# The front stage's second block of x: loaded behind the modulation's and K's weights, squared behind the first K products

## The chip, the cores and the metric

The kernel runs on one Trainium2 chip, the same program on each of its 8 cores. Each core has five engines that run their own instruction streams and meet on semaphores: TensorE (matmuls, PE in the profile), VectorE (DVE), ScalarE (ACT), GpSimd (POOL) and SyncE (SP), which here issues nearly all DMAs. The metric is the device time of the slowest core in microseconds. The kernel before took 949.69 us, the median of 3 runs (949.47 to 950.75).

## The reference

One layer of a hybrid backbone: latent tokens `x` (2048 x 1024) and context tokens (256 x 1024) go through a modulated RMSNorm and one input projection, and its columns feed attention and a bidirectional state-space scan. What the front stage computes of it:

```python
mod_l = jax.nn.silu(c) @ ada_w + ada_b
mod_c = jax.nn.silu(c_ctx) @ ada_w + ada_b
h_l = rms_norm(x_lat, norm_g) * (1 + sc_l) + sh_l
h_c = rms_norm(x_ctx, norm_g) * (1 + sc_c) + sh_c
p_l = h_l @ w_in
...
k_l = axial_rope(rms_norm(k_l.reshape(bsz, L, N_KV_HEADS, HEAD_DIM), k_norm_g))
```

`rms_norm` divides each token by the root of the mean of its 1024 squares. Everything behind the projection of K, V and dt (queries, gates, convolution, scan, attention, output projection, residual, final norm) belongs to later stages that the change does not touch.

## The kernel before

Each core projects all 2304 tokens (context first) to K, V and dt, and later its own share of the rest. x is held transposed, channels on the partitions: `x_low` has 8 groups of 128 channels. The tokens are cut into five blocks: block 0 has the 256 context tokens, blocks 1 to 4 have 512 each; a tile is 128 tokens, so block 0 has tiles 0 and 1, block 1 tiles 2 to 5, block 2 begins with tile 6.

For each block, in this order: ScalarE squares x (`squares`, line 471); the squares are summed over all channels on TensorE against a matrix of ones; ScalarE takes the root (`token_rms`, line 481); VectorE the reciprocal (`token_rstd`, line 691); GpSimd multiplies channel groups 0 to 5 by it and VectorE groups 6 and 7 (`scale_x`, lines 626 and 697); ScalarE applies the modulation's scale and shift (`modulate`, line 503) and rounds to the high part of h (line 517); VectorE subtracts for the low part (`split_h`, line 706). Then TensorE makes K and V of each tile from 24 matmuls each (`products`, lines 384 to 386: high x high, high x low, low x high).

Blocks 0 and 1 are summed by `add_squares` (line 325), 8 matmuls, one per channel group, on two slots of squares that ScalarE refills as TensorE frees them. From block 2 on, GpSimd adds the eight groups first (`add_over_channels`, line 645), and one matmul, `add_whole` (line 334), sums over the partitions. `add_whole(2)` stands behind V's products of tile 2.

The modulation vector needs 8 MB of `ada_w`, in four chunks: `mod_chunk(n)` on TensorE (line 345), `copy_row(n)` on ScalarE (line 491), `turn_row(n)` on TensorE (line 353), and last VectorE builds shift and scale (lines 719 to 724). `wk_hi`, `wk_lo` are K's weights split on VectorE (lines 91 and 93), `wv_hi`, `wv_lo` V's with the columns of dt (lines 730 to 736).

After a tile's products ScalarE's `take(n)` squares K for the head norm (line 560), copies it out (565, 567) and copies V and dt (574); VectorE's `total(n)` (744) and `rotate(n)` (751 to 770) normalise and rotate K; `turn_tile` (405) transposes it.

The order on each engine is the order of the program. On SP's queue the loads are: x of block 0, one chunk of `ada_w`, x of block 1, three chunks, K's weights, V's weights, x of block 2, dt's columns, small vectors (the bias of dt, the gains of K's norm with their broadcasts), the rope tables of blocks 0 and 1, x of blocks 3 and 4. `first_w` shares its memory with the two slots of squares, so its load waits for the sixteenth `add_squares` matmul. GpSimd's order is: scale block 0, scale block 1, scale the rope tables by the gains (line 634), the sums of block 2 on channel groups 1 to 3, dt of tile 0, the sums on groups 4 to 7, dt of tile 1, scale block 2.

## Time and profile before

| | us |
|---|---|
| median of 3 runs | 949.69 (949.47 to 950.75) |
| the profiled execution | 952.34 |
| span of its slowest core, from the first instruction to the last | 950.5 |
| spans of the eight cores | 932.2 to 950.5 |
| TensorE busy on that core | 841.7 (89%) |
| VectorE busy | 661.2 (70%) |
| GpSimd busy | 426.8 (45%) |
| ScalarE busy | 389.8 (41%) |

Times in rows are microseconds from the core's first instruction. A row of the timeline has start, duration, engine, line, operation, output and inputs, shape, the number of merged instructions, and in square brackets the idle time before it with what ended it. A row of the stretches has each engine's busy time with its instructions, TensorE's granted clock as a share of full speed, the busy share of the DMA engines and what they moved. "acc" is the bank of K's products, "staging" holds weights and later squares of block 2.

### The profile page before, as it was taken

What the parts mean: (1) busy time and instruction counts of PE and PEld (TensorE: products, weight loads), DVE (VectorE), ACT (ScalarE), POOL (GpSimd) and SP (SyncE); (2) the same over time, 40 slices, a digit from 0 to 9 for tenths busy, and PEclk for the clock granted to TensorE, in tenths of its full rate; (3) what the DMA queues carried; (4) which work ended last, traced back from release to release, by engine and by line L of the source; (5) the groups of instructions that cost most, each with busy time, mean ns of one, the idle gap of its engine ahead of it and who ended that gap; (6) DMA issues with size and microseconds to landing.
All of it is one profiled execution on the core that took longest, in us unless ns stands there. A gap on an engine that the chain in (4) does not pass through costs nothing. (4 is left out here: it accounts for less than half of the span.)

```text
span 950.5 us, 12216 instructions; the slowest of 8 cores (932.2 to 950.5 us)
## 1 busy us (share of the span) xinstructions
PE 841.7 (89%) x4585; PEld 631.4 (66%) x4585; DVE 661.2 (70%) x814; ACT 389.8 (41%) x698; POOL 426.8 (45%) x290
## 2 busy tenths in 40 slices
PE   4876898989999999999998879985999999999596
PEld 1375888978888787888788769772443443344385
DVE  1365999854578668866697698767667666776773
ACT  2392775424333133331333444531334433455431
POOL 0407785101255254435457645413246544578350
PEclk9987899999999999999999989975687888999798
DMA  8955123632313332233314795675136314000201
GB/s 268 307 158 177 51 62 95 172 117 71 66 37 64 78 73 58 48 78 73 83 36 112 214 259 135 152 162 151 40 114 138 105 66 132 12 12 7 89 1 44
DMA packets 110373, 97.88 MB, mean 103 GB/s; under 512 B 8649, under 2 KB 95721, under 8 KB 109291
## 3 DMA queue, kind: packets, MB, share of 16 engines
q1 hardware_dynamic: 103220, 91.21, 35.9%
q10 hardware_dynamic: 7095, 5.90, 1.9%
q8 instruction: 36, 0.59, 0.3%
q14 instruction: 22, 0.18, 0.1%
HBM read 82.11 MB, written 14.98 MB: 102 GB/s over the span
## 5 line engine op out<-in xcount | busy, mean ns | idle before, releaser
L1839 DVE SCALAR_TENSOR_TENSOR cm_y<-cm_cells,cols,cm_y 128x1036 f32<-128x1036 f32 (+1 forms) x80 | 147.6, 1845 | 2.8
L2558 ACT ACTIVATE at_prob<-at_ps_s 128x512 f32<-128x512 f32 x144 | 80.7, 596 | 121.9 <-PE at_ps_s L2449 121.1
L2602 DVE TENSOR_REDUCE at_top<-at_ps_max 128x2 f32<-128x1024 f32 (+1 forms) x80 | 85.5, 1113 | 58.7 <-PE at_ps_max L2469 58.1
L2405 POOL TENSOR_TENSOR at_sum_pool<-at_sum_pool,at_prob 128x1024 f32<-128x1024 f32 x32 | 77.4, 2419 | 76.6 <-ACT at_prob L2558 75.3
L824 PE MATMUL acc<-h_hi,cm_w_hi 128*128 128x512 f32 (+2 forms) x280 | 103.7, 370 | 3.1 <-POOL cm_w_lo L1745 3.1
L826 PE MATMUL acc<-h_hi,cm_w_lo 128*128 128x512 f32 (+2 forms) x280 | 101.5, 362 | 0.0
L825 PE MATMUL acc<-h_lo,cm_w_hi 128*128 128x512 f32 (+2 forms) x280 | 101.4, 362 | 0.0
L2496 PE MATMUL at_ps_o<-at_prob,at_v 128*64 128x512 f32 x288 | 86.9, 687 | 0.0
L1958 DVE TENSOR_TENSOR cm_xw<-cm_turn,far_cols 128x512 f32<-128x512 f32 (+1 forms) x48 | 25.2, 551 | 65.3 <-PE cm_turn L1211 48.9
L2449 PE MATMUL at_ps_s<-at_q,at_k_hi 128*128 128x512 f32 x144 | 70.1, 486 | 0.0
L2449 PEld LDWEIGHTS at_ps_s<-at_q,at_k_hi 128*128 128x128 f32 x144 | 30.1, 209 | 59.6 <-ACT at_prob L2558 37.3
L1502 ACT ACTIVATE cm_cells<-acc 128x512 f32<-128x512 f32 (+1 forms) x34 | 18.8, 556 | 121.4 <-PE acc L826 107.1
L626 POOL TENSOR_TENSOR x_low<-x_low,fr_rstd 128x512 f32<-128x512 f32 (+1 forms) x30 | 42.0, 1432 | 50.2 <-DVE fr_rstd L691 50.2
L2449 PE MATMUL at_ps_s<-at_q_shift,at_k_lo 128*128 128x512 f32 x144 | 61.9, 430 | 0.0
L824 PEld LDWEIGHTS acc<-h_hi,cm_w_hi 128*128 128x128 f32 x280 | 52.8, 189 | 11.0 <-POOL cm_w_lo L1745 3.5
L826 PEld LDWEIGHTS acc<-h_hi,cm_w_lo 128*128 128x128 f32 x280 | 52.8, 188 | 8.4
L825 PEld LDWEIGHTS acc<-h_lo,cm_w_hi 128*128 128x128 f32 x280 | 52.9, 189 | 7.6
L824 PE MATMUL cm_acc<-h_hi,cm_w_hi 128*128 128x512 f32 (+2 forms) x144 | 53.0, 368 | 4.8 <-DVEq L2043 3.7
L1745 POOL TENSOR_TENSOR cm_w_lo<-first_w,cm_w_hi 128x1024 fp32r<-128x1024 f32 x16 | 41.6, 2597 | 29.8 <-ACT cm_w_hi L1487 29.8
L2469 PE MATMUL at_ps_max<-at_k_hi,at_q 64*128 64x512 f32 (+1 forms) x80 | 37.3, 532 | 18.5 <-DVE at_top L2602 15.5
L826 PE MATMUL cm_acc<-h_hi,cm_w_lo 128*128 128x512 f32 (+2 forms) x144 | 51.9, 360 | 0.0
L825 PE MATMUL cm_acc<-h_lo,cm_w_hi 128*128 128x512 f32 (+2 forms) x144 | 51.8, 360 | 0.0
(298 smaller groups left out, 2299.3 us busy)
## 6 DMA issues: line engine op xcount, KB each, us to landing
first_w<-in_w_in_dram SPq DMA_DIRECT2D x18, 512.0 KB, 6.5
staging<-in_ada_w_dram SPq DMA_DIRECT2D x4, 2048.0 KB, 24.6
x_low<-in_x_t_dram SPq DMA_DIRECT2D x4, 2048.0 KB, 20.0
ou_early_raw<-in_w_out_dram SPq DMA_DIRECT2D x16, 512.0 KB, 7.6
ow_w_raw<-in_w_in_dram SPq DMA_DIRECT2D x10, 512.0 KB, 6.6
at_k_hi<-k_t SPq DMA_DIRECT2D x8, 576.0 KB, 10.6
fr_ada_gate<-in_ada_w_dram SPq DMA_DIRECT2D x8, 512.0 KB, 4.4
cm_w_raw<-cs_rows SPq DMA_DIRECT2D x16, 256.0 KB, 8.5
```

The costliest lines, as they stand in the source:

```text
L626: pool.tensor_tensor(x_part(g, k), x_part(g, k), rstd[:, g % 2, 0:BLOCKS[g][1]], ALU.mult).then_inc(x_scaled_pool, 1)
L824: pe.matmul(bank, w_hi[:, k], h_hi[:, k, tok:tok + width], start=(k == 0), stop=False)
L825: pe.matmul(bank, w_hi[:, k], h_lo[:, k, tok:tok + width], start=False, stop=False)
L826: last = pe.matmul(bank, w_lo[:, k], h_hi[:, k, tok:tok + width], start=False, stop=(k == KD - 1))
L1745: pool.tensor_tensor(w_lo_at[lo_slot[i]], w_raw_at[raw_slot[i]], w_hi_at[hi_slot[i]].bitcast(F32), ALU.subtract).then_inc(lo_by_pool, 1)
L1839: dve.scalar_tensor_tensor(out, src[:, k:k + width], tap, out, ALU.mult, ALU.add).then_inc(done, 1)
L2405: pool.tensor_tensor(sum_pool[:], left, pair_of(st.m, q).rearrange("p t c -> p (t c)"), ALU.add).then_inc(pool_added, 1)
L2449: last = pe.matmul(bank, k[:, u * P:(u + 1) * P], x.rearrange("p r t -> p (r t)"), start=first, stop=not first)
L2469: last = pe.matmul(ps_max[:, to:to + width], heads, k_hi[odd * HEAD_DIM:(odd + 1) * HEAD_DIM, g % HI_SLOTS, key:key + width], start=True, ...
L2496: last = pe.matmul(ps_o[odd * ODD:odd * ODD + HEAD_DIM, :], v[:, first + odd, g * HEAD_DIM:(g + 1) * HEAD_DIM], pair_of(m, first // 2)[:, ...
L2558: act.activation(pair_of(st.m, u // 2)[:, u % 2], ps_s[:, (u % 2) * HEADS_Q:(u % 2 + 1) * HEADS_Q], ACT.Exp).then_inc(exp_done, 1)
L2602: dve.tensor_reduce(top[:, r:r + 2, x:x + 1], pair, AX.X, ALU.max).then_inc(chunk_top, 1)
```

## The change

x of block 1 is loaded behind all four chunks of `ada_w` and K's weights, and the columns of dt ahead of V's weights and x of block 2. TensorE runs `add_squares(1)` behind the K products of tiles 0 and 1 and no longer between chunks 0 and 1. ScalarE copies all four rows of the modulation, modulates block 0, then squares block 1 and takes its root, takes tile 0, and then modulates block 1. VectorE makes the reciprocal and its share of the scaling of block 1, and `total(0)`, behind the splits of block 0 and of the weights. GpSimd's order is the same; its scaling of block 1 waits for the later reciprocal.

```diff
             load_x(0)
-            load_ada(0)
-            load_x(1)
-            for n in range(1, CHUNKS):
+            for n in range(CHUNKS):
                 load_ada(n)
             sync.dma_start(w_raw, w_in[:, :, 0:KW]).then_inc(k_landed, 16)
+            load_x(1)
+            sync.dma_start(dt_w, w_in[:, :, off_dt:off_dt + NH]).then_inc(v_landed, 16)
             sync.dma_start(wv_raw, w_in[:, :, KW:2 * KW]).then_inc(v_landed, 16)
             load_x(2)
-            sync.dma_start(dt_w, w_in[:, :, off_dt:off_dt + NH]).then_inc(v_landed, 16)
...
             mod_chunk(0)
-            add_squares(1, range(KD))
             mod_chunk(1)
...
             for n in range(2):
                 k_products(n)
+            add_squares(1, range(KD))
...
-            copy_row(0)
+            for n in range(CHUNKS):
+                copy_row(n)
+
+            act.wait_ge(vecs_ready, 4)
+            modulate(0, range(KD))
             squares(1, range(KD))
             token_rms(1)
-            for n in range(1, CHUNKS):
-                copy_row(n)
-
-            act.wait_ge(vecs_ready, 4)
-            modulate(0, range(KD))
-            modulate(1, range(4))
-            squares(2, range(4))
-            modulate(1, range(4, KD))
...
+            take(0)
+            modulate(1, range(4))
+            squares(2, range(4))
+            modulate(1, range(4, KD))
             for n in range(TILES + 3):
...
-                if n < TILES:
+                if 1 <= n < TILES:
                     take(n)
...
-            for g in range(2):
-                token_rstd(g)
-                scale_x(g)
+            token_rstd(0)
+            scale_x(0)
...
-            split_h(1, range(KD))
...
+            token_rstd(1)
+            scale_x(1)
+            total(0)
+            split_h(1, range(KD))
...
-                    total(n)
+                    if n:
+                        total(n)
```

## Rows read from the trace of the kernel before

**Rows 1.** Spans and mean granted TensorE clock, by core.
```profile
core 0: 945.6 us, clock 0.923
core 1: 950.5 us, clock 0.920
```

**Rows 2.** ScalarE's timeline, end of the front: core 1, then core 0.
```profile
213.09 0.88 ACT L1502 ACTIVATE cm_cells<-acc 128x256 f32<-128x256 f32 x2 [2.90 <-PEq L1371]
...
208.71 0.87 ACT L1502 ACTIVATE cm_cells<-acc 128x256 f32<-128x256 f32 x2 [2.86 <-PEq L1371]
```

**Rows 3.** Stretches of core 1: PE, PEld, DVE, ACT, POOL busy, clock, DMA.
```profile
84.00:88.00 4.00, 4.00 (x13) 2.86 (x14) 1.36 (x1) 2.06 (x7) 0.00 (x0) 0.50 0.01 4
88.00:162.00 74.00, 63.64 (x457) 61.19 (x456) 73.28 (x80) 48.62 (x118) 55.83 (x44) 0.93 0.19 58
162.00:200.00 38.00, 38.00 (x304) 38.00 (x304) 29.76 (x54) 18.44 (x56) 6.68 (x11) 1.00 0.61 170
```

**Rows 4.** VectorE's timeline: five rows of core 1, then two of core 0.
```profile
46.03 1.23 DVE L91 CAST fr_wk_hi<-staging 128x2048 fp32r<-128x2048 f32 x1 [6.90 <-DMA staging<-in_w_in_dram]
...
66.83 0.69 DVE L706 TENSOR_TENSOR h_lo<-x_low,h_hi 128x512 fp32r<-128x512 f32 x1 [0.53 <-ACT h_hi L517]
...
73.52 1.81 DVE L757 TENSOR_TENSOR fr_both<-fr_raw,fr_rope 128x512 f32<-128x512 f32 x1
...
86.64 3.35 DVE L691 RECIPROCAL fr_rstd<-fr_rstd 128x512 f32<-128x512 f32 x1 [8.49 <-ACT fr_rstd L481]
...
96.86 3.45 DVE L706 TENSOR_TENSOR h_lo<-x_low,h_hi 128x512 fp32r<-128x512 f32 x2
...
47.20 1.23 DVE L91 CAST fr_wk_hi<-staging 128x2048 fp32r<-128x2048 f32 x1 [7.15 <-DMA staging<-in_w_in_dram]
...
80.81 3.35 DVE L691 RECIPROCAL fr_rstd<-fr_rstd 128x512 f32<-128x512 f32 x1 [1.26 <-ACT fr_rstd L481]
```

**Rows 5.** TensorE's timeline of core 1.
```profile
25.10 7.52 PE L325 MATMUL fr_ss<-first_w,fr_ones 128*128 128x512 f32 x16 [2.02 <-ACT first_w L471]
...
60.91 0.28 PE L386 MATMUL acc<-fr_wk_hi,h_lo 128*128 128x256 f32 x1
...
83.84 2.05 PE L334 MATMUL fr_ss<-staging,fr_ones 128*128 128x512 f32 x2 [7.88 <-POOL staging L645]
```

**Rows 6.** GpSimd's timeline: four rows of core 1, then two of core 0.
```profile
36.81 8.36 POOL L626 TENSOR_TENSOR x_low<-x_low,fr_rstd 128x512 f32<-128x512 f32 x6 [9.79 <-DVE fr_rstd L691]
71.25 2.28 POOL L634 TENSOR_TENSOR fr_rope<-fr_rope,fr_gains 128x128 f32<-128x128 f32 x4 [26.09 <-DMA fr_rope<-in_rope_dram]
...
78.23 5.46 POOL L645 TENSOR_TENSOR staging<-staging 128x512 f32<-128x512 f32 x4
...
90.08 9.68 POOL L626 TENSOR_TENSOR x_low<-x_low,fr_rstd 128x512 f32<-128x512 f32 x6 [6.17 <-DVE fr_rstd L691]
...
63.36 3.90 POOL L634 TENSOR_TENSOR fr_rope<-fr_rope,fr_gains 128x128 f32<-128x128 f32 x4 [17.29 <-DMA fr_rope<-in_rope_dram]
...
72.52 6.30 POOL L645 TENSOR_TENSOR staging<-staging 128x512 f32<-128x512 f32 x4
```

**Rows 7.** The stretch of core 1 in which the weights land.
```profile
20.00:46.00 26.00, 23.15 (x96) 6.79 (x91) 8.77 (x6) 9.72 (x17) 12.92 (x12) 1.00 0.99 309
```

**Rows 8.** ScalarE's timeline of core 1.
```profile
50.16 1.09 ACT L503 ACTIVATE x_low<-x_low,shift,scale 128x256 f32<-128x256 f32 x2 [1.79 <-DVE scale L724]
...
56.56 1.50 ACT L503 ACTIVATE x_low<-x_low,shift,scale 128x512 f32<-128x512 f32 x2
...
67.41 1.14 ACT L517 ACTIVATE h_hi<-x_low 128x512 fp32r<-128x512 f32 x2
...
91.90 0.82 ACT L503 ACTIVATE x_low<-x_low,shift,scale 128x512 f32<-128x512 f32 x1 [3.92 <-POOL x_low L626]
```

**Rows 9.** TensorE, clock and DMA late: core 4, then core 1.
```profile
700.00:750.00 50.00, 47.65 (x214) 0.97 0.52 144
...
700.00:750.00 50.00, 48.10 (x191) 0.79 0.47 135
```

4 lines of the change are left out of this document (2 added, 2 removed).

## The prediction, made before the kernel was run

> **What bounds the kernel now.** The time is that of the slowest of eight cores, and the cores do not wait for one another, so I first read the spans of the cores [rows 1]: core 1 sets the time with 950.5 us, core 0 stands at 945.6. The change lies in the first fifth of the span, so next I read when a core leaves the front stage, by the first copy of the columns stage: 213.09 us on core 1, 208.71 us on core 0 [rows 2]. What lies behind that is 950.5 - 213.1 = 737.4 us on core 1 and 945.6 - 208.7 = 736.9 us on core 0. The change touches none of it.
>
> Inside the front the busy times by stretch show which engine sets the pace [rows 3]. From 88 to 162 us VectorE is busy 73.28 of 74 us and TensorE 63.64, so VectorE sets it; from 162 to 200 us TensorE is busy 38.00 of 38. Both stretches are rigid: what delays their beginning delays the end of the front by as much. They begin with one instruction, the reciprocal for block 2 (line 691), at 86.64 us on core 1, after 8.49 us in which VectorE sat idle [rows 4]. From there to the end of the front are 213.09 - 86.64 = 126.5 us on core 1, and 208.71 - 80.81 = 127.9 us on core 0 [rows 2, 4]. **So the question is when that reciprocal of block 2 can start.**
>
> Followed backwards: it waits for ScalarE's square root, that for `add_whole(2)` on TensorE at 83.84 us, and that one waited 7.88 us for GpSimd's sums over channels [rows 5]. In GpSimd's timeline [rows 6] those sums (line 645) end at 78.23 + 5.46 = 83.7 us, behind the scaling of the rope table, and in front of that stands an idle stretch of 26.09 us that ended with the landing of the rope table. On core 0 the same table was scaled from 63.36 us and the reciprocal ran at 80.81, 6 us earlier than on core 1 [rows 4, 6]. The bound ahead of the reciprocal is now a landing, and GpSimd is idle before it.
>
> **What the change gains.** x of block 1 (2048 KB) leaves its place ahead of three chunks of the modulation's weights and of K's. From 20 to 46 us the DMA engines are 0.99 busy and move 309 GB/s [rows 7], so each of these lands 2.10 MB / 309 GB/s = 6.8 us sooner. K's weights landed at 46.03 us and the modulation of block 0 began at 50.16 [rows 4, 8]; it moves to 43.4. The K products of tiles 0 and 1, which ended at 60.91 + 0.28 = 61.2 us [rows 5], end at 54.4. This gives nothing by itself, as the reciprocal of block 2 does not wait for the first modulation. The rope table is no earlier: the same bytes stand ahead of it, in another order. The other entries on SP's queue do not decide either. The load of dt's columns moves ahead of wv and x2, and the split of V's weights is off the path on both sides, since V's products now queue behind the squares. The load of `first_w` waits for the sixteenth square sum, now at 61.9, when SP is still issuing the loads of x3 and x4.
>
> **What it costs.** The squares of block 1 leave a gap (TensorE ran them from 25.10 in 7.52 us, while weights were still landing [rows 5]) and become serial work behind K's products:
> 1. TensorE, `add_squares(1)` behind the K products of tile 1: 54.4 + 7.5 = 61.9 us.
> 2. Square root and reciprocal: before, the sums ended at 32.6 and GpSimd began to scale at 36.81 [rows 5, 6], 4.2 us later. So GpSimd begins at 66.1.
> 3. GpSimd's queue in its order: six scalings of block 1, the rope table, three sums, dt, four sums. Short end: 8.36 for the scaling, and from the rope table to the last sum 83.7 - 71.25 = 12.4 us, together 20.8 us. Long end, with VectorE at work beside it: 9.68 (block 2's scaling) and core 0's 72.52 + 6.30 - 63.36 = 15.5 us, together 25.1 us [rows 6]. The sums end at 86.9 to 91.2 instead of 83.7. The landing of the rope table (71.25) is now covered by the scaling, whose end is at 74.5 to 75.8.
> 4. TensorE has its own way to the same point. ScalarE has to modulate block 1, square block 2 and modulate again, which took it 67.41 + 1.14 - 56.56 = 12.0 us [rows 8] with nothing to wait for. Now its first value comes 1.8 us behind GpSimd's start (block 2: scaling from 90.08, modulation at 91.90 [rows 6, 8]), at 67.9, and it follows GpSimd's pace of 1.4 to 1.6 us a channel for the first half: the eighth high part is there at about 82. The split of h behind it takes 0.69 us a piece with GpSimd idle and 1.73 beside it (two in 3.45 us) [rows 4]; the last low part comes at about 84.4. K's products of tile 2 end there, and V's take another 24 matmuls at 38.0 us / 304 [rows 3], 3.0 us, or twice that at half clock. `add_whole(2)` could start at 87.4 to 90.4, about when GpSimd lets it.
> 5. `add_whole(2)` itself took 2.05 us at a granted clock of 0.50 [rows 3, 5], so about 1.0 at full clock; the square root behind it and the hop to VectorE take 86.64 - 85.89 = 0.75 us.
>
> The reciprocal of block 2 starts at 86.9 + 1.0 + 0.75 = 88.7 us at the short end and at 91.2 + 2.05 + 0.75 = 94.0 at the long end. I take the middle, 91.4: TensorE has only 3 us of products in the 13 us in which it follows the modulation of block 1, so half clock at `add_whole(2)` is likely, and VectorE works beside GpSimd for only part of the time. Core 1 loses 91.4 - 86.6 = 4.8 us: 955.3. Core 0 had a lead from its early rope table and loses it, since the scaling of block 1 now ends later than the table lands on either core. Its K weights came 1.2 us later (47.20 against 46.03 [rows 4]), so its reciprocal runs at 92.6, 11.8 us later, and its span is 945.6 + 11.8 = 957.4. That is the slowest core, 6.9 us over the 950.5 of now. The profiled execution took 952.34 us, 1.8 over its span and 2.65 over the median of 949.69; the same 6.9 us on the median give **956.6 us**.
>
> The neighbours on the new path: ScalarE's `take(0)` now stands ahead of the modulation of block 1 and waits for V's products of tile 0 (61.9 + 3.0 = 64.9), before the first scaled channel at 67.9: covered by 3 us. VectorE's rotation of tile 0 has three products of up to 1.81 us beside GpSimd [rows 4]; it now follows ScalarE's `take(1)` at about 85.5 and ends near 90.5, just ahead of the reciprocal that stands behind it on VectorE. That holds the middle value from a third side.
>
> GpSimd beside VectorE has its price in rows (1.73 against 0.69 us for a split of h). The Trainium skill, GPSIMD Engine Reference, section 1. Specifications, says that GpSimd's SBUF interfaces are shared with VectorE and that instructions with two SBUF inputs contend. This speaks against the change, which puts the eight splits of block 1 beside GpSimd's work; by that rule the long end would be the sum, with the reciprocal at 94.0.
>
> **The rivals.**
> - **Half clock earlier.** Without the squares of block 1 TensorE has only one chunk's products to do in each 6.8 us between landings. At 84 us it came out of 7.88 us of idleness at a granted clock of 0.50 [rows 3, 5]. If the squares of block 1 run at half clock they take 7.5 us more, and a late chunk may cost 4: 961 to 968 us. Against it: the gap of 2.02 us before 25.10 did no harm, since 7.52 us for eight sums is the full-clock pace of about 1 us each. The Trainium skill, TensorE: Matmul & The Clock Gate, section What's actually happening, calls the throttled state the default that activity releases, which leans towards this rival.
> - **Only core 1's short end counts.** If core 0's remainder of 736.9 us is a few us shorter in other executions and GpSimd's chain takes 20.8 us, the loss is 88.7 - 86.6 = 2.1 us: 951.8.
> - **Faster.** Core 1 has a stretch late in the kernel at a granted clock of 0.79, from 700 to 750 us, where core 4 has 0.97 [rows 9]; on 50 us this is worth 50 x (1 - 0.79 / 0.97) = 9.3 us. If the new timing of the front brings core 1, and core 0 with it, into the other case, the result is 956.6 - 9.3 = 947.3 us. It decides from the point where both cores change over; nothing in the front's rows ties the two places together.
> - **No change.** TensorE needs only 63.6 of the 74 us behind 88 [rows 3]. If the order there gives way, the delay could vanish at the handover at 162 us: 949.7. Against it, VectorE idles for 0.7 us in that stretch.
>
> **How the numbers follow.** Forecast (reciprocal from 88.7 to 96 us, some 953 to 961) 0.58; half clock earlier 0.12; core 1's short end 0.15; faster 0.07; no change 0.08. The range goes from core 1's short end less 0.8 to the lowest of the clock's case plus 1: 951.0 to 962.0; left out are faster, no change, and some half of the clock's case. 0.2% is 1.9 us, about what a measurement of this kernel can tell from no change. Faster 0.07; within it 0.11 (no change and a fifth of the short end); slower 0.82.
>
> **What the new profile would show.** Right: the modulation of block 0 near 43.4; the squares of block 1 from about 54.4; GpSimd's scaling of block 1 from about 66, with no wait for the rope table behind it; the reciprocal of block 2 at 89 to 94 us on all cores, those with an early table losing most; the front's end 126 to 128 us behind it. Wrong: the first modulation less than 6 us earlier, a reciprocal before 87 us, or a front that ends less than 126 us behind it.

## The result, and the profile after

The changed kernel took 961.89 us, the median of 4 runs (957.24 to 964.82), against 950.22 (949.47 to 951.1, 4 runs) for the kernel before in the same comparison: 11.7 us more, a ratio of 1.0118 (95% interval 1.0076 to 1.016). The forecast was 6.9 us more, 956.6: the sign held, and the size fell short by 4.8 us. The measured 961.89 lies above the 953 to 961 that the prediction gave its own case, and inside the stated range (951.0 to 962.0) by 0.1 us, which is luck: one of the four executions took 964.82. Some executions fall into a slower state, in which one die runs over 1% longer at a lower granted clock or the time lies over 1.5% above the fastest of the kernel; every ratio with an interval below leaves them out, while medians and means are of all executions. The profiled execution took 961.8 us. Its spans and mean granted clocks, two of the eight cores:

```profile
core 1: 947.2 us, clock 0.931
...
core 5: 960.0 us, clock 0.917
```

Core 1, which set the time before [rows 1], is now the fastest; core 5 sets it. So I read core 5, and core 1 beside it.

ScalarE's timeline of core 5: the first modulation of block 0, the root of block 1's sums, the copy of V of tile 0 in `take(0)`, the first modulations of block 1, the last squares of block 2, and the end of the front.

```profile
44.60 1.09 ACT L502 ACTIVATE x_low<-x_low,shift,scale 128x256 f32<-128x256 f32 x2 [1.79 <-DVE scale L722]
...
63.03 0.69 ACT L480 ACTIVATE fr_rstd<-fr_ss,eps 128x512 f32<-128x512 f32 x1 [1.22 <-PE fr_ss L324]
...
66.23 0.41 ACT L569 ACTIVATE own_cols<-fr_v_acc 128x288 f32<-128x288 f32 x1 [1.62 <-PE fr_v_acc L384]
69.03 0.82 ACT L502 ACTIVATE x_low<-x_low,shift,scale 128x512 f32<-128x512 f32 x1 [2.39 <-POOL x_low L625]
...
81.90 2.18 ACT L470 ACTIVATE staging<-x_low 128x512 f32<-128x512 f32 x4
...
222.12 0.88 ACT L1505 ACTIVATE cm_cells<-acc 128x256 f32<-128x256 f32 x2 [2.91 <-PEq L1374]
```

The front ends at 222.12 us, 9.0 behind core 1's 213.09 [rows 2]; the rest of the kernel took 960.0 - 222.1 = 737.9 us, against 737.4 on the slowest core of before. Between the slowest cores of the two profiled executions the span differs by 9.5 us (950.5 to 960.0), and 9.0 of it is the front. On core 5 itself the front grew by 8.2 us and the rest by 11.1. TensorE's timeline of core 5: last chunk of the modulation, squares of block 1, last products of tile 2, `add_whole(2)`.

```profile
35.23 5.30 PE L344 MATMUL acc<-staging,silu_c 128*2 128x512 f32 x16 [2.66 <-DMA staging<-in_ada_w_dram]
...
55.57 7.42 PE L324 MATMUL fr_ss<-first_w,fr_ones 128*128 128x512 f32 x16
...
90.96 0.29 PE L384 MATMUL fr_v_acc<-fr_wv_hi,h_lo 128*128 128x288 f32 x1
91.33 1.10 PE L333 MATMUL fr_ss<-staging,fr_ones 128*128 128x512 f32 x2
```

The squares of block 1, at 25.10 before [rows 5], run at 55.57, behind the K products. V's last product of tile 2 ends at 91.25 us, 0.1 us ahead of `add_whole(2)`. GpSimd's timeline of core 5, unbroken from its first scaling of block 1 to the last sum:

```profile
67.19 9.28 POOL L625 TENSOR_TENSOR x_low<-x_low,fr_rstd 128x512 f32<-128x512 f32 x6 [39.61 <-DVE fr_rstd L690]
76.43 3.14 POOL L633 TENSOR_TENSOR fr_rope<-fr_rope,fr_gains 128x128 f32<-128x128 f32 x4
79.53 5.10 POOL L644 TENSOR_TENSOR staging<-staging 128x512 f32<-128x512 f32 x3
84.59 0.69 POOL L669 TENSOR_TENSOR dt_raw<-own_cols,fr_dt_bias 128x32 f32<-128x32 f32 x1
85.25 5.93 POOL L644 TENSOR_TENSOR staging<-staging 128x512 f32<-128x512 f32 x4
```

The wait for the rope table (26.09 us on core 1 [rows 6]) is gone, and what stands in its place is work: 91.2 - 67.2 = 24.0 us of it. Its last sum ends at 91.18 and V's last product at 91.25, so on this core two branches reach `add_whole(2)` within 0.1 us. VectorE's timeline of core 5, K's weights, splits of h beside GpSimd, and the reciprocal of block 2:

```profile
38.40 1.23 DVE L91 CAST fr_wk_hi<-staging 128x2048 fp32r<-128x2048 f32 x1 [14.14 <-DMA staging<-in_w_in_dram]
...
72.06 5.82 DVE L705 TENSOR_TENSOR h_lo<-x_low,h_hi 128x512 fp32r<-128x512 f32 x4 [2.20 <-ACT h_hi L516]
...
93.19 3.35 DVE L690 RECIPROCAL fr_rstd<-fr_rstd 128x512 f32<-128x512 f32 x1 [3.16 <-ACT fr_rstd L480]
```

All eight cores, in us, read from the same rows of each (the first modulation of block 0; the reciprocal of block 2; the front's end; the span less the front's end):

| core | first mod. before, after | reciprocal before, after | front's end before, after | rest before, after |
|---|---|---|---|---|
| 0 | 52.18, 42.84 | 80.81, 91.23 | 208.71, 219.15 | 736.9, 732.5 |
| 1 | 50.16, 47.60 | 86.64, 96.20 | 213.09, 222.64 | 737.4, 724.6 |
| 2 | 52.23, 47.69 | 86.04, 96.47 | 212.45, 224.44 | 726.2, 730.2 |
| 3 | 51.27, 46.59 | 81.90, 95.33 | 208.39, 223.37 | 726.8, 729.0 |
| 4 | 55.36, 44.29 | 83.82, 92.74 | 211.68, 221.60 | 733.6, 734.8 |
| 5 | 51.08, 44.60 | 85.94, 93.19 | 213.88, 222.12 | 726.8, 737.9 |
| 6 | 52.16, 45.63 | 90.38, 93.95 | 218.32, 222.80 | 727.1, 730.9 |
| 7 | 52.09, 43.92 | 80.89, 92.34 | 208.81, 221.27 | 723.4, 727.8 |
| mean | 52.1, 45.4 | 84.6, 93.9 | 211.9, 222.2 | 729.8, 731.0 |

From the first modulation to the reciprocal it is now 48.3 to 48.8 us on every core; before it was 28.5 to 38.2. The mean span rose by 11.4 us (941.7 to 953.1), 10.3 of it in the front. Core 1's first modulation came only 2.6 us sooner. Its timeline shows where 3.3 us of the gain in landings were lost: 2.7 in TensorE's last chunk, and 0.65 in a turn of a row behind it (1.70 us, 1.05 before).

```profile
36.61 6.27 PE L344 MATMUL acc<-staging,silu_c 128*2 128x512 f32 x16 [2.75 <-DMA staging<-in_ada_w_dram]
...
45.21 1.70 PE L352 MATMUL fr_v_acc<-fr_add_pairs,fr_t_hi 66*128 66x2 f32 x8 [1.35 <-ACT fr_t_hi L490]
```

Stretches of TensorE by core (busy, clock, DMA share, GB/s), core 0, then core 1, across that chunk:

```profile
36.00:40.00 4.00, 3.75 (x22) 1.00 1.01 324
...
36.00:40.00 4.00, 3.39 (x10) 0.50 1.02 311
```

The same chunk in the kernel before, in TensorE's timelines of core 1 and core 4:

```profile
42.48 3.60 PE L345 MATMUL acc<-staging,silu_c 128*2 128x512 f32 x16 [0.83 <-DMA staging<-in_ada_w_dram]
...
46.03 5.26 PE L345 MATMUL acc<-staging,silu_c 128*2 128x512 f32 x16 [3.05 <-DMA staging<-in_ada_w_dram]
```

Ten matmuls in 4 us at a granted 0.50 (1.2 GHz) against 22 at 1.00 (2.4 GHz). The chunk took 3.60 us on cores 0, 4 and 7, and 6.27, 6.48, 6.46, 5.30 and 5.30 on cores 1, 2, 3, 5 and 6. In the kernel before the chunk came some 8 us later; it took 3.60 us on seven cores, and on core 4, behind the longest gap (3.05 us), it ran in part at half clock too, in 5.26.

### The profile page after: what moved, and what is told of

The parts are those of the page before. It is cut to its first block and busy times, and to the rows that moved or that the text cites. A ratio compares the mean times of both kernels' runs of the same rounds, so it can differ in the third digit from the quotient of the medians.

```text
span 960.0 us, 12216 instructions; the slowest of 8 cores (947.2 to 960.0 us)
## 1 busy us (share of the span) xinstructions
PE 850.2 (89%) x4585; PEld 642.3 (67%) x4585; DVE 664.1 (69%) x814; ACT 389.6 (41%) x698; POOL 430.0 (45%) x290
## 5 line engine op out<-in xcount | busy, mean ns | idle before, releaser
L1842 DVE SCALAR_TENSOR_TENSOR cm_y<-cm_cells,cols,cm_y 128x1036 f32<-128x1036 f32 (+1 forms) x80 | 143.3, 1791 | 2.8
L827 PE MATMUL acc<-h_hi,cm_w_hi 128*128 128x512 f32 (+2 forms) x280 | 107.1, 382 | 5.0 <-POOL cm_w_lo L1748 5.0
L828 PE MATMUL acc<-h_lo,cm_w_hi 128*128 128x512 f32 (+2 forms) x280 | 104.8, 374 | 0.0
L829 PE MATMUL acc<-h_hi,cm_w_lo 128*128 128x512 f32 (+2 forms) x280 | 104.7, 374 | 0.0
L2499 PE MATMUL at_ps_o<-at_prob,at_v 128*64 128x512 f32 x288 | 81.2, 646 | 0.0
L2452 PEld LDWEIGHTS at_ps_s<-at_q,at_k_hi 128*128 128x128 f32 x144 | 28.4, 198 | 56.4 <-ACT at_prob L2561 38.4
L827 PEld LDWEIGHTS acc<-h_hi,cm_w_hi 128*128 128x128 f32 x280 | 55.5, 198 | 13.2 <-POOL cm_w_lo L1748 5.5
L829 PEld LDWEIGHTS acc<-h_hi,cm_w_lo 128*128 128x128 f32 x280 | 55.6, 199 | 8.5
L828 PEld LDWEIGHTS acc<-h_lo,cm_w_hi 128*128 128x128 f32 x280 | 55.7, 199 | 7.7
L2452 PE MATMUL at_ps_s<-at_q_shift,at_k_lo 128*128 128x512 f32 x144 | 59.3, 412 | 0.0
L382 PE MATMUL acc<-fr_wk_hi,h_hi 128*128 128x256 f32 x144 | 48.0, 333 | 11.7 <-DVE h_lo L705 11.7
L828 PE MATMUL cm_acc<-h_lo,cm_w_hi 128*128 128x512 f32 (+2 forms) x144 | 53.3, 370 | 0.0
## 6 DMA issues: line engine op xcount, KB each, us to landing
cm_w_raw<-cs_rows SPq DMA_DIRECT2D x16, 256.0 KB, 10.3
```

The costliest lines, as they stand in the source:

```text
L382: pe.matmul(to, h_hi[:, k, tok], hi[:, k], start=(k == 0), stop=False)
L827: pe.matmul(bank, w_hi[:, k], h_hi[:, k, tok:tok + width], start=(k == 0), stop=False)
L828: pe.matmul(bank, w_hi[:, k], h_lo[:, k, tok:tok + width], start=False, stop=False)
L829: last = pe.matmul(bank, w_lo[:, k], h_hi[:, k, tok:tok + width], start=False, stop=(k == KD - 1))
L1842: dve.scalar_tensor_tensor(out, src[:, k:k + width], tap, out, ALU.mult, ALU.add).then_inc(done, 1)
L2452: last = pe.matmul(bank, k[:, u * P:(u + 1) * P], x.rearrange("p r t -> p (r t)"), start=first, stop=not first)
```

## The experiments

These runs come from three chips, on which the kernel before itself ran from 942 to 992 us. So I read each kernel twice: the front's rows in its profiled execution against the 84.6 and 211.9 us above, and the spans of all its executions **at equal clock**. Over 38 executions of the kernel before (304 core spans) a core's span falls by 4.8 us for each 0.01 of its mean granted clock (correlation -0.94); each span is brought to a clock of 0.92 by that slope, and the mean is set against that of the kernel before on the same chip (two standard errors over executions beside it). The last two columns have the mean granted clock and the median time, each beside that of the kernel before.

The column is a guide and not a proof, since a part of the mean clock is a kernel's own doing. In the first comparison's profiled executions the clock from 225 us on is nearly the same (0.932 before, 0.929 after, means over the cores), and over the first 100 us, where TensorE now has more gaps, it fell from 0.913 to 0.855. That is 0.058 x 100 / 950 = 0.006 of the mean clock, by the slope 3 us, which the column takes out although the change brought it. There the four executions of the changed kernel come out at +4.8 at equal clock, against a single execution of the kernel before (the only one with its cores' spans; at equal clock the 17 on one other chip lie between 941.7 and 949.4, and this one at 949.8), where the front grew by 10.3; on a second chip four against seventeen give +9.9 (after_again below).

All runs together:

| kernel | reciprocal, mean | front's end, mean | at equal clock | mean clock, before's | median, before's |
|---|---|---|---|---|---|
| e1_before_delayed | 91.5 | 218.2 (+6.3) | +6.7 ± 2.4 | 0.912, 0.929 | 971.53, 953.14 |
| e2_x_early | 99.8 | 228.4 (+16.5) | +16.4 ± 2.0 | 0.899, 0.929 | 988.33, 953.14 |
| e3_squares_first | 101.3 | 227.7 (+15.8) | +15.8 ± 1.7 | 0.916, 0.929 | 980.30, 953.14 |
| e4_before_small_early | 85.0 | 212.0 (+0.1) | +2.0 ± 1.6 | 0.931, 0.929 | 964.34, 953.14 |
| e5_after_rope_first | 93.5 | 219.6 (+7.7) | +6.3 ± 1.9 | 0.904, 0.922 | 977.62, 960.10 |
| e6_warm | 92.8 | 222.5 (+10.6) | +11.6 ± 2.0 | 0.902, 0.922 | 982.38, 960.10 |
| e7_before_swap_on_chip | 80.9 | 211.7 (-0.2) | -1.4 ± 1.9 | 0.913, 0.922 | 963.64, 960.10 |
| e7_again | 80.4 | 208.7 (-3.2) | +1.2 ± 1.0 | 0.910, 0.921 | 963.29, 959.02 |
| e8_squares_before_k | 93.0 | 222.5 (+10.6) | +9.0 ± 2.1 | 0.891, 0.922 | 990.11, 960.10 |
| e9_all_branches | 92.4 | 218.9 (+7.0) | +8.4 ± 1.8 | 0.912, 0.921 | 977.04, 959.02 |
| after_again | 93.7 | 223.4 (+11.5) | +9.9 ± 1.1 | 0.910, 0.921 | 976.69, 959.02 |
| e10_take_behind | 91.9 | 221.1 (+9.2) | +9.2 ± 1.9 | 0.923, 0.931 | 966.22, 950.48 |

The ratios that the text below does not give are 1.0386 (1.0194 to 1.0577) for e6, and 1.0194 (0.9941 to 1.0446) for e7_before_swap_on_chip and 1.0192 (0.9937 to 1.0448) for e9, which do not rule out no change. The ratio of e3, 1.0334, rests on one of its six executions, and e4, e5, e8 and e10 have none, so their times rest on the column at equal clock.

**Is the front rigid behind the reciprocal?** The kernel before, with seven products of GpSimd's own put ahead of its sums:

```diff
             scale_rope(1)
+            pool.wait_ge(ident_landed, 16)
+            pool.wait_ge(wv_split, 2)
+            for i in range(7):
+                if i:
+                    pool.wait_ge(padded, i)
+                pool.tensor_tensor(pad, bcast(keep["ident"][:], [(0, 4), (1, P)]), bcast(keep["ident"][:], [(0, 4), (1, P)]), ALU.mult).then_inc(padded, 1)
             squares_of_next(0)
```

> The kernel before, with seven more GpSimd products of 128x512 between the scaling of the rope tables and the sums of block 2 (some 1.35 us each, 9.5 us together); nothing else of the change. Theory A (the loss is the later reciprocal of block 2, and all that follows is rigid): the reciprocal runs 9.5 us later on every core (90 to 100 us), the end of the front 9.5 us later, and the time is 950.2 + 9.5 = 959.7 us, within 3 of the changed kernel. Theory B (most of the 11.7 us lie in the clock's behaviour during the weights' chunks and late in the kernel, or in the other order of the engines): the delay is partly made up, since TensorE has slack from 88 to 162 us, and the time stays under 956.

The products were cheaper than expected, 8.26 us for seven, and the mean reciprocal moved by 6.9 us; part of the rest lies in the start, as GpSimd began on the rope table at 69.08 us on core 1 and at 71.25 before [rows 6]. GpSimd, VectorE and ScalarE of core 1:

```profile
71.31 8.26 POOL L666 TENSOR_TENSOR fr_ada_gate<-ident 128x512 f32<-128x512 f32 x7
...
92.17 3.35 DVE L699 RECIPROCAL fr_rstd<-fr_rstd 128x512 f32<-128x512 f32 x1 [15.74 <-ACT fr_rstd L483]
...
220.09 0.88 ACT L1510 ACTIVATE cm_cells<-acc 128x256 f32<-128x256 f32 x2 [2.92 <-PEq L1379]
```

From the reciprocal to the front's end it is 127.9 us on this core, and the mean front moved by 6.3 us, the time at equal clock by 6.7, the ratio to 1.015 (1.0022 to 1.0277). A delay of the reciprocal reaches the end of the kernel, and nothing else of the change is needed for it. What lies between is rigid in its order, not in its length: over all runs here the front ends 126.0 to 128.0 us behind the reciprocal on cores with a granted clock of 0.93 or more from 162 to 200 us, and 131.8 to 132.3 us behind it on all cores with 0.81 there. In the changed kernel cores 4 to 7 had 0.91 and took 128.9.

**What is the load order worth?** The changed kernel with x of block 1 back in its old place in SP's queue:

```diff
             load_x(0)
-            for n in range(CHUNKS):
+            load_ada(0)
+            load_x(1)
+            for n in range(1, CHUNKS):
                 load_ada(n)
...
-            load_x(1)
```

> The changed kernel with the load of block 1's x put back ahead of the last three chunks of the modulation's weights; all engines keep the changed order. Theory A (the chain from the first modulation through K's products, squares, scaling and sums sets the front): the first modulation is 6 to 7 us later again, near 51, and with it the reciprocal of block 2 (near 100 us on all cores) and the time: 961.9 + 6 = 968 us. Theory B (what was lost is lost to the loads' order or to gaps on TensorE between landings): no worse than the changed kernel, 958 to 962.

ScalarE and VectorE of core 1:

```profile
52.23 1.09 ACT L503 ACTIVATE x_low<-x_low,shift,scale 128x256 f32<-128x256 f32 x2 [1.79 <-DVE scale L723]
...
100.71 3.35 DVE L691 RECIPROCAL fr_rstd<-fr_rstd 128x512 f32<-128x512 f32 x1 [3.15 <-ACT fr_rstd L481]
```

From the modulation to the reciprocal it is 48.48 us, as in the changed kernel; only its beginning has moved, to 49.3 to 53.3 us over the cores. The mean reciprocal came at 99.8 us, as expected. The ratio is 1.0402 (1.0292 to 1.0512), twice the expected 968 against 950.2; at equal clock it is 16.4 us, near the expected 18, and the rest goes with a mean clock of 0.899, for which no run shows the cause. In the front the two parts come apart: the order of compute costs some 16 us, the order of loads gives back 6.

**Must the squares wait for the modulation?** The changed kernel with the squares of block 1 ahead of the modulation of block 0 on ScalarE, and ahead of K's products on TensorE. VectorE's reciprocal and its share of the scaling of block 1 move too, ahead of the splits of block 0:

```diff
                 turn_row(3)
+            add_squares(1, range(KD))
...
                 k_products(n)
-            add_squares(1, range(KD))
...
+            squares(1, range(KD))
+            token_rms(1)
             act.wait_ge(vecs_ready, 4)
             modulate(0, range(KD))
-            squares(1, range(KD))
-            token_rms(1)
...
+            token_rstd(1)
+            scale_x(1)
             split_h(0, range(KD))
...
-            token_rstd(1)
-            scale_x(1)
             total(0)
```

> The changed order of loads, but block 1 is squared, summed, rooted and scaled as soon as its x lands, ahead of the modulation of block 0 and of K's products. Theory A (the place behind K's products costs, the order of loads does not): squares of block 1 on TensorE near 46 to 54 us, GpSimd scales from 58, the rope table's landing (61 to 75) bounds the sums again or ScalarE's later squares of block 2 do; reciprocal of block 2 at 84 to 89 us, time 951 to 956. Theory B (the order of loads costs): over 958.

The reciprocal came at 100.2 to 102.7 us, far from the expected 84 to 89. On core 1 GpSimd had scaled block 1 at 69.0. The rows are TensorE's squares, then two of VectorE, three of ScalarE, and GpSimd's sums:

```profile
46.06 9.65 PE L324 MATMUL fr_ss<-first_w,fr_ones 128*128 128x512 f32 x16 [3.50 <-ACT first_w L470]
...
62.15 8.14 DVE L705 TENSOR_TENSOR h_lo<-x_low,h_hi 128x256 fp32r<-128x256 f32 x8
...
74.82 0.95 DVE L736 TENSOR_TENSOR fr_wv_lo<-fr_k_sq,fr_wv_hi 128x256 fp32r<-128x256 f32 x1
...
75.87 0.39 ACT L555 ACTIVATE fr_k_sq<-acc 128x256 f32<-128x256 f32 x1 [13.05 <-DVE fr_wv_lo L736]
...
79.42 0.41 ACT L569 ACTIVATE own_cols<-fr_v_acc 128x288 f32<-128x288 f32 x1 [2.56 <-PE fr_v_acc L385]
79.73 1.51 ACT L502 ACTIVATE x_low<-x_low,shift,scale 128x512 f32<-128x512 f32 x2
...
85.90 4.09 POOL L644 TENSOR_TENSOR staging<-staging 128x512 f32<-128x512 f32 x3 [10.41 <-ACT staging L470]
```

The squares ran 9 us earlier and the reciprocal came 7.4 us later than in the changed kernel. Two things work against the gain. The first modulation of block 0, now behind squares that wait for x of block 1, came at 56.3 to 58.5 us, 12 us later in the mean; from it to the reciprocal it is 43.9 to 44.2 us instead of 48.5. And ScalarE sat idle for 13.05 us ahead of `take(0)`, with scaled channels of block 1 waiting behind it. `take(0)`, which stands ahead of block 1's modulation, is itself a branch of the chain. It waited here for VectorE: the splits of block 0 began only behind VectorE's share of the scaling and ran beside GpSimd (8.14 us for eight, 1.02 each, where the changed kernel has 0.42 to 0.43), so K's products of tile 0 came late, and so did the split of V's weights. `take(0)` waits for that split as well, since the columns of dt lie in the memory that it squares K into. The run moved the order on three engines at once, so it does not tell what each of them costs. That its time is over 958, as the other theory had it, does not make the order of loads the cost, since e2 shows that this order gives time back.

**Which branch holds the 48.5 us?** GpSimd's first: the changed kernel with the rope tables scaled ahead of block 1. The swapped gains are copied on GpSimd for this, from the plain ones, and their two loads are gone.

```diff
-            scale_x(1, range(ON_POOL))
-            pool.wait_ge(gains_landed, 48)
+            pool.wait_ge(gains_landed, 16)
+            for half in range(2):
+                pool.tensor_copy(quarters(gains[:, 1], half), quarters(gains[:, 0], 1 - half)).then_inc(gains_swapped, 1)
+            pool.wait_ge(gains_swapped, 2)
             pool.wait_ge(bias_landed, 16)
...
             scale_rope(1)
+            scale_x(1, range(ON_POOL))
```

> The changed kernel with two edits on GpSimd's side: the swapped gains are copied on GpSimd from the plain ones instead of being loaded in 64-byte pieces, and the rope tables are scaled ahead of block 1, not behind it. Theory A (the serial chain behind K's products sets the reciprocal of block 2): with no slow small loads the tables land before 62 us, their scaling (2.3 to 3.9 us) leaves the chain, and the reciprocal of block 2 comes 3 us sooner in relation to the first modulation: 45.5 instead of 48.5 us behind it; time 3 us under the changed kernel, still 7 over the one before. Theory B (ScalarE's squares of block 2, not GpSimd, end last): under 1 us.

Core 1, modulation at 44.34: GpSimd's last sums, then TensorE's last V product of tile 2 and `add_whole(2)`:

```profile
81.88 6.09 POOL L641 TENSOR_TENSOR staging<-staging 128x512 f32<-128x512 f32 x4 [0.38 <-ACT staging L467]
...
89.56 0.29 PE L381 MATMUL fr_v_acc<-fr_wv_hi,h_lo 128*128 128x288 f32 x1
89.69 1.02 PE L330 MATMUL fr_ss<-staging,fr_ones 128*128 128x512 f32 x2
```

GpSimd is done at 88.0 and the sum over partitions starts at 89.69, when V's products end. Mean from modulation to reciprocal 47.6 us: 0.9 gained where 3 came free on GpSimd. TensorE was next, as step 4 of the prediction had it. So TensorE's side alone: `add_squares(1)` ahead of K's products, nothing else.

```diff
+            add_squares(1, range(KD))
             pe.wait_ge(wk_split, 1)
...
                 k_products(n)
-            add_squares(1, range(KD))
```

> The changed kernel with TensorE's sums of block 1's squares moved ahead of the K products of tiles 0 and 1 (ScalarE's order as changed: it squares block 1 behind the modulation of block 0). Theory A: the sums start at 52 instead of 55 to 58 us, but V's product of tile 0 is then 6 us later against them, so `take(0)` is no longer covered (it had 3 us) and holds up ScalarE's modulation of block 1 and squares of block 2. GpSimd's scaling is 3 to 4 us sooner, the reciprocal of block 2 0 to 3.5 us sooner in relation to the first modulation. Theory B (the chain is not what counts): no change in the reciprocal.

48.1 us on the mean, 0.5 gained. Moved ahead, the squares are paced by ScalarE, which is still modulating block 0 (TensorE on core 1), and `take(0)` is no longer covered, as expected: ScalarE waited 5.07 us in it for V of tile 0.

```profile
52.74 9.35 PE L324 MATMUL fr_ss<-first_w,fr_ones 128*128 128x512 f32 x16 [7.74 <-ACT first_w L470]
```

Then both together, and `add_whole(2)` ahead of V's products of tile 2 (only the edit that is new):

```diff
             def v_products(n):
+                if n == 2:
+                    add_whole(2)
                 products(n, v_acc, wv_hi, wv_lo, VW, v_taken, v_done)
-                if n in squares_at:
+                if n in squares_at and n > 2:
                     add_whole(squares_at[n])
```

> The changed kernel with both edits of the GpSimd side (swapped gains copied on the chip, rope tables scaled ahead of block 1), the sums of block 1's squares ahead of the first K products, and `add_whole(2)` ahead of V's products of tile 2 on TensorE. Each of the first two alone bought only 0.4 to 0.9 us, since TensorE's own way to `add_whole(2)` ended 1.3 to 2 us behind GpSimd's sums. Theory A (two branches of nearly equal length from the first modulation to `add_whole(2)`): with both relieved the reciprocal of block 2 runs 42 to 45 us behind the first modulation instead of 48.5. Rival (ScalarE's order alone sets it, as `take(0)` waits for V's product of tile 0): 47 us or more.

47.1 to 47.8 us: the rival held. GpSimd, ScalarE and TensorE of core 1 say why:

```profile
65.80 8.98 POOL L624 TENSOR_TENSOR x_low<-x_low,fr_rstd 128x512 f32<-128x512 f32 x6 [4.90 <-DVE fr_rstd L692]
...
70.58 0.41 ACT L568 ACTIVATE own_cols<-fr_v_acc 128x288 f32<-128x288 f32 x1 [5.07 <-PE fr_v_acc L381]
70.89 1.51 ACT L501 ACTIVATE x_low<-x_low,shift,scale 128x512 f32<-128x512 f32 x2
...
89.45 2.04 PE L330 MATMUL fr_ss<-staging,fr_ones 128*128 128x512 f32 x2 [4.67 <-POOL staging L643]
```

`take(0)` again: ScalarE waits 5.07 us for V of tile 0 while block 1 is already being scaled. And `add_whole(2)`, now behind 4.67 us in which TensorE is idle, took 2.04 to 2.05 us on all eight cores where it had taken 1.10, so half clock took back 0.9 us. The last kernel puts `take(0)` and `total(0)` back behind block 1's modulation, on top of this one:

```diff
-            take(0)
             modulate(1, range(4))
...
-                if 1 <= n < TILES:
+                if n < TILES:
                     take(n)
...
-            total(0)
...
-                    if n:
-                        total(n)
+                    total(n)
```

> The kernel with all branches shortened, and take(0) put back behind block 1's modulation on ScalarE, with total(0) behind the splits on VectorE. In the kernel with all branches shortened ScalarE stood idle for 5.07 us ahead of take(0)'s copy of V (70.58 us on core 1), while GpSimd had begun to scale block 1 at 65.80, so the first modulation of block 1 came at 70.89 instead of about 67.7. Theory (take(0) is what held that kernel): the first modulation of block 1 starts within 2.5 us of GpSimd's scaling, the squares of block 2 end some 1.5 to 3 us sooner, GpSimd's sums with them, and from the first modulation of block 0 to the reciprocal of block 2 it is 44.5 to 46 us instead of 47.0 to 47.8; the front's end follows by 1.5 to 2.5 us. Rival (TensorE's own products of tiles 0 to 2 or GpSimd's chain hold it): 47 us and more as before, with add_whole(2) waiting for TensorE or GpSimd at mod0 + 44. Time against the kernel before: still slower, since 45 us behind the first modulation at 45 is a reciprocal at 90, some 5 us behind the 84.6 of the kernel before.

On cores 1, 3, 5, 6 and 7 it is 45.1 to 45.6 us, as expected; on cores 0, 2 and 4 it is 47.1 to 47.7. The mean is 46.2, 1.2 less than in e9. GpSimd's and ScalarE's rows of core 1:

```profile
67.13 9.38 POOL L623 TENSOR_TENSOR x_low<-x_low,fr_rstd 128x512 f32<-128x512 f32 x6 [4.36 <-DVE fr_rstd L691]
...
68.96 0.82 ACT L501 ACTIVATE x_low<-x_low,shift,scale 128x512 f32<-128x512 f32 x1 [5.30 <-POOL x_low L623]
```

The modulation of block 1 follows the scaling by 1.8 us, and the scaling waited for the reciprocal. GpSimd on core 0:

```profile
64.53 0.36 POOL L652 COPY fr_gains<-fr_gains 128x32 f32<-128x32 f32 x2 [36.59 <-DMA fr_gains<-in_k_norm_g_dram]
65.23 0.88 POOL L631 TENSOR_TENSOR fr_rope<-fr_rope,fr_gains 128x128 f32<-128x128 f32 x2 [0.34 <-DMA fr_rope<-in_rope_dram]
66.81 1.75 POOL L631 TENSOR_TENSOR fr_rope<-fr_rope,fr_gains 128x256 f32<-128x256 f32 x2 [0.70 <-DMA fr_rope<-in_rope_dram]
68.52 6.72 POOL L623 TENSOR_TENSOR x_low<-x_low,fr_rstd 128x512 f32<-128x512 f32 x5
```

Here, as on cores 2 and 4, the scaling waits for nothing but the work on the rope table in front of it, and that had waited for the gains, which landed at 64.53 us (59.12 on core 1), and for the table: with both ahead of block 1 their landing is back on the path. So four branches (GpSimd, TensorE, `take(0)` on ScalarE, the landings) stand within 3 us of one another, and shortening three of them gave 2.4 us. The front did not end sooner by 1.5 to 2.5 us, as expected, but at 221.1 us, 2.2 later than in e9: on cores 2, 3, 6 and 7 the granted clock from 162 to 200 us was 0.81 and the front ended 132 us behind the reciprocal. At equal clock this kernel is still 9.2 us slower than before, which cannot be told from the changed kernel's 9.9.

**Half clock at the last chunk.** The changed kernel with 21 short matmuls of ones in TensorE's gaps ahead of and behind the last two chunks:

```diff
             turn_row(0)
+            keep_warm(2)
             mod_chunk(2)
             turn_row(1)
+            keep_warm(7)
             mod_chunk(3)
             turn_row(2)
+            keep_warm(4)
             turn_row(3)
+            keep_warm(8)
```

> The changed kernel with 21 short matmuls of ones on ones (128 columns, into a bank that is free then) in TensorE's gaps between the landings of the weights' chunks; their results are not used. Theory C (on five of eight cores the last chunk ran at half clock because TensorE had gaps where the squares of block 1 had stood): the last chunk takes 3.6 us on every core instead of up to 6.5, the first modulation comes at 42.5 to 44.5 us everywhere (it was 42.8 to 47.7), and the front ends 1.5 us sooner in the mean, up to 4 on the worst cores. Theory A alone says the same for the front that follows: 48.5 us from the first modulation to the reciprocal of block 2. If the clock does not answer, no change, or some 1 us lost to the added matmuls.

TensorE of core 5:

```profile
36.13 3.60 PE L344 MATMUL acc<-staging,silu_c 128*2 128x512 f32 x16 [1.94 <-DMA staging<-in_ada_w_dram]
```

The chunk took 3.60 us on seven of eight cores (5.30 on core 3), against three of eight above and two of eight in the changed kernel's other profiled execution. So what TensorE does in the gap bears on its clock at the chunk, and it need not fill the gap: 1.94 us here and 2.81 on core 1 were still idle. The mean modulation moved only from 45.4 to 44.6, since the chunk began 0.8 us later in the mean (36.7, 35.9 above), and the front's end did not move (222.5), though the reciprocal came 1.2 sooner: cores 4 to 7 then ran at a granted 0.81 from 162 to 200 us. At the chunk the half clock cost 1.5 us in the mean (5.1 against 3.60).

**Can the old kernel's wait be shortened?** The gap before the kernel's sums was the landing of the rope table, behind four small loads. Two tries on the kernel before. First the small loads on ScalarE's queue at the start, and the rope tables ahead of x of block 2:

```diff
+            load_rope(0)
+            load_rope(1)
             load_x(2)
...
-            sync.dma_start(gains[:, 0], io["k_norm_g"].broadcast_to([P, HEAD_DIM])).then_inc(gains_landed, 16)
...
-            load_rope(0)
-            load_rope(1)
...
+            act.dma_start(gains[:, 0], io["k_norm_g"].broadcast_to([P, HEAD_DIM])).then_inc(gains_landed, 16)
...
```

> The kernel before, with the dt bias and the gains of K's norm loaded from ScalarE's queue at the very start and the two rope tables ahead of x of block 2; nothing of the change. Theory A (in the kernel before the landing of the rope tables bounds the sums of block 2): GpSimd has its tables before 60 us, the sums end near 76, the reciprocal of block 2 runs near 79 us on all cores instead of 80.8 to 90.4 (mean 84.6), and the time is some 5 us less: 945. Theory B (the landing is not the bound, or the front's end is not what sets the time): 949 to 951.

No gain. ScalarE and VectorE of core 1:

```profile
31.48 1.15 ACT L464 ACTIVATE first_w<-x_low 128x512 f32<-128x512 f32 x2 [4.43 <-DMA x_low<-in_x_t_dram]
...
91.06 3.35 DVE L691 RECIPROCAL fr_rstd<-fr_rstd 128x512 f32<-128x512 f32 x1 [2.05 <-ACT fr_rstd L474]
```

The first squares of block 1 began at 31.48 us on this core, as soon as its x had landed, where the kernel before began them at 24.41 with no wait. Everything behind them moved too: the mean first modulation from 52.1 to 56.4 us. The table's landing itself was out of the way, as the reciprocal ran 28.2 to 28.9 us behind the first modulation on seven cores (30.1 on core 6; 28.5 to 38.2 before). So what was gained there was lost at the start, and the mean reciprocal stood at 85.0 against 84.6. Then the swapped gains copied on GpSimd in place of their two loads, in the old order (twice, on two chips):

```diff
-            for half in range(2):
-                sync.dma_start(quarters(gains[:, 1], half),
-                               swap[:, :, 1 - half].broadcast_to([P, 2, QUARTER])).then_inc(gains_landed, 16)
...
+            for half in range(2):
+                pool.tensor_copy(quarters(gains[:, 1], half), quarters(gains[:, 0], 1 - half)).then_inc(gains_swapped, 1)
...
```

> The kernel before with the swapped gains copied on GpSimd from the plain ones instead of loaded in 64-byte pieces; nothing of the change. Theory A' (two bounds end close together on the sums of block 2 in the kernel before: the rope tables' landing, and ScalarE's work, 28.5 us from the first modulation to the reciprocal): the DMA engines no longer idle from 57 to 66 us, the tables land before 62 us, and the reciprocal of block 2 runs 28.5 us behind the first modulation on all cores, at 79 to 84 us instead of up to 90; the front's end is 3 to 5 us sooner in the mean, the time 945 to 948. If the small loads did not cause the idle stretch: no change.

> The kernel before with the swapped gains copied on GpSimd instead of loaded in 64-byte pieces, in more rounds. The reciprocal of block 2 at 79.6 to 82.3 us on all cores (it was 80.8 to 90.4), the front's end at 206 to 210 us where the granted clock from 162 to 200 us is 1.00 (208 to 218 before). Theory A: the time is 3 to 5 us under the kernel before. Rival (remainders cover it): within 1 us of it.

In the first the reciprocal stood at 79.6 to 82.3 us, but the mean front ended at 211.7, no sooner than before (211.9), as six cores had a granted 0.81 from 162 to 200 us. In the second the rope table is scaled at 59.49 us on core 1 instead of 71.25 [rows 6], the reciprocal stands at 79.0 to 82.6 us on all cores, 28.9 us behind the first modulation on core 1 (the other bound of the kernel before, which its cores 0, 4 and 7 showed already), and the mean front ends 3.2 us sooner. The time did not follow: 963.29 against 959.02 us, ratio 1.009 (1.0034 to 1.0146), and the expected gain of 3 to 5 us is missed. A part of that goes with the clock, but not all: at equal clock the spans are 1.2 ± 1.0 us longer, where the front is 3.2 shorter. TensorE's stretches of core 0 in this kernel, then in the kernel before:

```profile
215.00:375.00 160.00, 160.00 (x761) 0.81 0.25 54
```

```profile
215.00:375.00 160.00, 156.73 (x850) 1.00 0.24 60
```

Cores 0 to 3 left the front within 0.4 us of one another (206.65 to 207.06) and then ran 160 us at a granted 0.81, 761 matmuls where 850 stood. The Trainium skill, TensorE: Matmul & The Clock Gate, section Seeing it yourself, names a peak-current limit of a die at 13/16 of the clock, 81%, set off when several of its cores run dense matmuls; 0.81 is the level that these rows show, and four cores of one die share it. The page has the limit take the whole die; on the other die of this run cores 4 and 5 had 0.81 from 162 to 200 us and cores 6 and 7 had 1.00, so here a pair of cores had it alone.

The changed kernel once more, on the chip of the second one:

> The changed kernel again, beside the two that follow. Theory A: the first modulation at 42.8 to 47.7 us, the reciprocal of block 2 48.5 us behind it on every core, the front's end at 219 to 225 us; which core is slowest changes from execution to execution, as what lies behind the front takes 724 to 738 us on any of them and not always longest on the same. Rival (a core's remainder belongs to the core): cores 0, 1 and 4 or 5 are slowest each time. Time 957 to 965 where the clock is as before.

Reciprocal 48.3 to 48.8 us behind the modulation again, front +11.5 us, ratio 1.0244 (1.0061 to 1.0427), +9.9 us at equal clock. What exceeds that in the time goes with the mean clock, 0.910 against 0.921, of which a part is again the front's own (0.854 over its first 100 us in the profiled execution). The slowest cores of its four executions were 4, 6, 1 and 0, so which core is last does change, and the rival, that a long rest belongs to cores 0, 1 and 4 or 5, fails at core 6.

## Why the prediction was right, and where it was short

**Right: the mechanism.** The squares of block 1 became serial work behind K's products; the rope table's landing was covered; GpSimd's chain took 24.0 us (said: 20.8 to 25.1); the squares took 7.42 (7.5); GpSimd began 4.2 us behind them (4.2); `take(0)` was covered, by 2.39 us (3). From the first modulation to the reciprocal the prediction had 48.0 us, the cores show 48.3 to 48.8. The delay reached the front's end, 128.2 us behind the reciprocal in the mean (said: 126 to 128; four cores have 128.9), and e1 shows the same for a delay alone. The spread between the cores closed, and of those with an early table core 3 lost 13.4 us at the reciprocal, core 7 11.5 and core 0 10.4, while core 6, latest before, lost 3.6. Core 2 lost 10.4 without an early table, as its chunk ran at half clock. On two of the prediction's own signs the profile says otherwise: the reciprocal lies above its 89 to 94 us on cores 1, 2 and 3 (up to 96.5), and the first modulation came less than 6 us earlier on these three (2.6 to 4.7), which it had named as a sign of being wrong.

**Short: the start of the chain.** The step "it moves to 43.4" took the earliest first modulation of the eight (core 1, 50.16) and subtracted the whole 6.8 us. The mean moved by 6.7, but from 52.1 to 45.4, and core 1 itself gained only 2.6: its last chunk started 5.9 us sooner (36.61 against 42.48), took 2.7 longer at half clock, and the turn of a row 0.65. That chunk is the part of the half-clock rival that came true, on five cores (one before), and the measured time lies at the lower end of the 961 to 968 that this rival was given; e6 removes it on all but one core. The squares themselves, which that rival also named, ran at full clock. With the start 2.0 us later and the chain 0.5 longer, the mean reciprocal is 93.9 instead of 91.4.

**Short: which core is last.** The step "That is the slowest core" gave the long rest of 736.9 us to core 0 and moved core 1 by 4.8 us. Core 1 moved by 9.6, and every core left the front between 219 and 224 us; the rest of 738 us then fell on core 5, and in the other three runs cores 1, 4 and 2 were last. Of the 4.8 us that the forecast fell short, 2.6 are in the profiled execution's span (957.4 said, 960.0 measured: reciprocal +0.6, front behind it +1.0, rest +1.0, set against core 0's terms), and 2.2 are that the profiled execution of before stood 2.1 above the median of this comparison, and the one of after stands at its median.

**Wrong in detail.** TensorE's own way to `add_whole(2)` was given 87.4 to 90.4 us; on core 5, whose squares ended 1.1 us later than the prediction's, it ended at 91.25, as late as GpSimd's sums. `add_whole(2)` was taken as likely at half clock (2.05 us); it ran in 1.10 on all eight cores. The costs of work beside GpSimd were between the ends: four splits of h in 5.82 us are 1.46 each, against 0.69 and 1.73. The Trainium skill's rule (GPSIMD Engine Reference, section 1. Specifications) would have had the reciprocal at 94.0 on core 1's clock; the mean is 93.9, but 2.0 of its 2.5 us above the forecast are the later start, and GpSimd's chain stayed 1.1 us under the long end.

**The rival "faster"** is half true: core 1's late stretch at a low clock did go away.

```profile
700.00:750.00 50.00, 47.65 (x214) 20.82 (x212) 38.30 (x36) 22.28 (x41) 30.23 (x15) 0.97 0.51 144
```

It had 0.79 there [rows 9], its rest fell from 737.4 to 724.6 us, and its span by 3.3 us with a front 9.6 us longer. But the slowest of eight cores counts, and another took its place.

**Open.** Kernels whose fronts bring the cores closer together (after_again, e7_again) have a mean clock 0.011 lower than the kernel before, worth 5 us by the slope. That does not account for e7_again, where some 4 us between the front's gain and the spans at equal clock stay unexplained; so it is shown that a delay in the front reaches the end, and not that a gain does. e4, whose reciprocals are as far apart as before (81.5 to 91.1), has 0.931 against 0.929. That cores in step draw the lower clock fits these, but no run changes the step alone, and e10, with its reciprocals within 2.2 us, lowers it by 0.008 only, and e1, whose reciprocals are 6.6 us apart, lowers it by 0.017; the cause is argued and not shown.

## What to carry to other kernels

Moving a block's preparation from a gap into the serial chain costs its whole length, however much sooner the chain begins: here 6.7 us of earlier landings paid for 16 us of longer chain. Before pricing such a move, take the start from all cores and not from the best, write down every branch that meets at the critical instruction (here four within 3 us), and add each operation that was moved ahead on an in-order engine, even one that looks covered (`take(0)`). With eight unsynchronised cores forecast the distribution of spans, since the slowest place moves to another core, and before believing a few microseconds compare spans at equal clock, stage by stage where the profile allows it, since a change that adds gaps lowers the mean clock by itself.

## What the runs showed of the hardware

Beyond half and full clock there is a granted 0.81 that lasts (160 us on four cores of a die in e7_again), with 761 matmuls where the kernel before ran 850 in the same stretch. Whole dies have it, and in other stretches pairs of cores alone. Over 304 spans of the kernel before, a core's span falls by 4.8 us per 0.01 of its mean granted clock. In the changed kernel a chunk of 16 matmuls took 5.30 to 6.48 us on five cores, behind 2.2 to 3.1 us of idleness, and 3.60 on three, behind 2.1 to 2.4; with seven short matmuls ahead of the idle time it took 3.60 on seven cores, behind up to 2.8 us. Small loads can cost more than their bytes: with four of 16 to 32 KB issued at the start, the first squares of block 1 began 7 us later on core 1, and from 0 to 7 us later over the cores (e4). In the kernel before, the small loads left the DMA engines all but idle ahead of the rope table on core 1; its stretch:

```profile
57.00:66.00 9.00, 7.73 (x57) 7.53 (x57) 7.00 (x10) 9.00 (x16) 0.00 (x0) 0.95 0.05 8
```

8 GB/s for 9 us; cores 2, 5 and 6 had 20 to 30 in this stretch, the other four 114 to 195. With the two swapped loads replaced by a copy on GpSimd (e7_again) all cores had 158 to 295 there, and GpSimd began on the table 12 us sooner on core 1 and 6.8 us sooner in the mean.
